# Rests of the down projection's operands on one engine, with GpSimd's sums held behind them

**Profiler page.** How to read it: one execution, slowest core, us unless ns; L and a number is a source line. 1 busy time by engine, 2 the same in 40 slices (tenths; PEclk the granted TensorE clock), 3 DMA queues, 4 the chain that set the end, 5 groups by cost and what they waited for, 6 DMA issues and landing times.

```text
span 3405.3 us, 43528 instructions
## 1 busy us (share of the span) xinstructions
PE 3307.8 (97%) x16884; PEld 2669.4 (78%) x16884; DVE 2155.5 (63%) x3125; ACT 1135.6 (33%) x2070; POOL 1547.7 (45%) x910
## 2 busy tenths in 40 slices
PE   8999999999999999999999989999999999999997
PEld 7778778778778989677888877789886778888775
DVE  5777655777657143878676665631458876667556
ACT  2230451230442000655333344510027543334443
POOL 4435324435324433126565665544330466566553
PEclk9999999999999999999999999999999999999998
DMA  4112103112101111003322253311110222324532
GB/s 156 44 43 68 59 26 92 38 38 79 59 26 44 54 40 63 13 13 129 112 100 104 93 219 136 121 44 50 38 63 7 85 92 97 115 99 171 196 126 80
DMA packets 98883, 275.16 MB, mean 81 GB/s; under 512 B 22912, under 2 KB 23296, under 8 KB 89216
## 3 DMA queue, kind: packets, MB, share of 16 engines
q1 hardware_dynamic: 76448, 241.20, 20.1%
q10 hardware_dynamic: 22240, 31.27, 2.9%
HBM read 214.24 MB, written 58.98 MB: 80 GB/s over the span
## 4 chain that ended last, share of the span: by engine, by line
PE 79%; DVE 9%; issue 8%; POOL 2%; ACT 1%; DMA 1%; ACTq 0%; POOLq 0%; DVEq 0%
PE ps L939 33%; PE ps L1411 32%; PE ps L973 5%; DVE sl_r L2677 2%; PE ps L1093 2%; PE ps L1133 2%; PE ps L1064 2%; POOL w_lo L726 1%; POOL w_hi L723 1%; DVE st L2015 1%; PE ps L988 0%; DVE in_lo L2005 0%; PE ps L1315 0%; DVE xt L1996 0%; PE ps L1311 0%
## 5 line engine op out<-in xcount | busy, mean ns | idle before, releaser
L1411 PE MATMUL ps<-sl_r,sl_r 128*128 128x512 f32 x5544 | 1282.4, 393 | 36.2 <-DVE sl_r L2677 30.8
L1411 PEld LDWEIGHTS ps<-sl_r,sl_r 128*128 128x128 f32 x5544 | 1047.2, 190 | 270.0 <-issue 30.3
L723 POOL TENSOR_TENSOR w_hi<-w_raw,ones_r 128x512 fp32r<-128x512 f32 x220 | 279.1, 1268 | 1091.9 <-PE ps L939 1018.3
L939 PE MATMUL ps<-in_hi,w_hi 128*128 128x512 f32 x1920 | 613.9, 401 | 16.6 <-DVE in_lo L2005 9.6
L939 PE MATMUL ps<-in_hi,w_lo 128*128 128x512 f32 x1920 | 599.5, 393 | 0.0
L939 PE MATMUL ps<-in_lo,w_hi 128*128 128x512 f32 x1920 | 598.1, 393 | 0.0
L939 PEld LDWEIGHTS ps<-in_hi,w_hi 128*128 128x128 f32 x1920 | 347.8, 189 | 109.9 <-issue 44.3
L939 PEld LDWEIGHTS ps<-in_lo,w_hi 128*128 128x128 f32 x1920 | 359.0, 188 | 81.3 <-issue 5.7
L939 PEld LDWEIGHTS ps<-in_hi,w_lo 128*128 128x128 f32 x1920 | 357.4, 188 | 79.6 <-issue 5.8
L813 POOL TENSOR_TENSOR sl_r<-sl,sl_r 128x1024 fp32r<-128x1024 f32 x92 | 247.4, 2702 | 313.2 <-ACT sl_r L1775 300.4
L726 POOL TENSOR_TENSOR w_lo<-w_raw,w_hi 128x512 fp32r<-128x512 f32 x220 | 336.2, 1528 | 17.3
(11 more groups left out here) (235 smaller groups left out, 4340.6 us busy)
## 6 DMA issues: line engine op xcount, KB each, us to landing
w_raw<-w_in SPq DMA_DIRECT2D x136, 512.0 KB, 3.3
raw_pair<-w_ffn SPq DMA_DIRECT2D x68, 1024.0 KB, 5.1
sl<-op_kept SPq DMA_DIRECT2D x70, 512.0 KB, 5.3
op_kept<-sl SPq DMA_DIRECT2D x44, 512.0 KB, 3.0
op_kept<-st SPq DMA_DIRECT2D x22, 512.0 KB, 2.7
x_put_away<-xt SPq DMA_DIRECT2D x16, 512.0 KB, 7.8
xt<-x_put_away SPq DMA_DIRECT2D x16, 512.0 KB, 6.5
op_kept<-st SPq DMA_DIRECT2D x22, 256.0 KB, 2.0
```

The source lines that it names most:

```text
L723: pool.tensor_tensor(w_hi[:, j, cols], w_raw[:, j, cols], ones[:, 0:1].broadcast_to([P, HALF]), ALU.mult).then_inc(pool_own, 1)
L939: last = pe.matmul(ps[:, (2 * j if bank is None else bank) + h, :], w[:, w_slot, (w_k + k) * P:(w_k + k + 1) * P], part[:, k0 + k, h * HAL ...
L1411: last = pe.matmul(ps[:, to[name], :], ring(sl_r, p, wp[w])[:, k * P:(k + 1) * P], part, start=(name in ("P1", "P5") and k == 0 and wp is ...
```

**Starting point.**

| | before |
|---|---|
| median of 3 runs | 3409.59 us (3406.78 to 3411.47) |
| the profiled execution | 3407.07 us, span 3405.3 us |
| granted TensorE clock, mean | 0.991 |
| TensorE (PE) busy | 3307.8 us, 97% of the span |
| VectorE (DVE) busy | 2155.5 us, 63% |
| ScalarE (ACT) busy | 1135.6 us, 33% |
| GpSimd (POOL) busy | 1547.7 us, 45% |
| L1411, the feed-forward matmuls | 5544 matmuls, 1282.4 us busy |

**Task.**

```python
D_MODEL = 1024; DEPTH = 2; SEQ = 1024
FFN_HIDDEN = 2816                      # 22 chunks of 128
for l in range(DEPTH):
    ...                                # norm, retention and attention, h = h + mix @ w_out[l]
    u = rmsnorm_2(h, ffn_norm[l])
    h = h + (jax.nn.silu(u @ w_gate[l]) * (u @ w_up[l])) @ w_down[l]
return rmsnorm_2(h, final_norm)
```

**Patch.** All rests of the down projection's operands are made by VectorE; before, GpSimd made B11 and B21 of each group, and B22 of the first. Their order among VectorE's work is another, and ScalarE rounds in another order. GpSimd's weight sums of the pair after a border's first pair start only when the last rest (T4, second half) is made. The last chunk pair's combinations (`make_ops`) go from pair 22 to pair 23, into slots of their own, and the transfers which keep them in HBM follow.

```diff
 W_LO = {"A22": (4, 0), "A11": (4, 1), "A12": (1, 1), "S1": (5, 0), "S3": (5, 1), "S2": (6, 0), "S4": (6, 1)}
 G_SLOT, T_SLOT = 48, 49
-DOWN_RING = (RING[0], (48, 9, 10, 11, 51, 17, 18))
+DOWN_RING = (RING[0], (48, 9, 10, 11, 49, 17, 18))
 LAST_SLOTS = {"B11": (30, 31, 32), "T1": (34, 35, 36), "T2": (38, 39, 40), "B21": (33, 37, 41), "T3": (42, 43, 44),
-              "B22": (45, 19, 49), "T4": (50, 46, 47)}
+              "B22": (45, 19, 51), "T4": (50, 46, 47)}
+SQUARES = (None, 12, 13, 14, 15, 20, 21)
 OPERANDS = tuple(x for _, _, x in PRODUCTS)
+OP_SLOTS = ((7, T_SLOT), (3, 2))
 KEPT_AT = {"B11": 0, "B21": 1, "B22": 2, "T1": 3, "T3": 4, "T2": 5, "T4": 6}
-SQUARES = (None, 12, 13, 14, 15, 20, 21)
-ON_POOL = (("B11", "B21", "B22"), ("B11", "B21"), ("B11", "B21"))
 LAST_ORDER = (0, 4, 1, 5, 2, 6, 3, 7)
...
-def lo_index(g, op, h, pool):
-
-    ops = [x for x in OPERANDS if (x in ON_POOL[g]) == pool]
-    before = sum(2 * len([x for x in OPERANDS if (x in ON_POOL[f]) == pool]) for f in range(g))
-    return before + 2 * ops.index(op) + h + 1
+def half_made(g, op, h):
+
+    return 2 * len(OPERANDS) * g + 2 * OPERANDS.index(op) + h + 1
...
                 else:
                     to = op_kept[l, 2 * i - 1:2 * i + 1, j].rearrange("a p n -> p a n")
-                    of = (st[:, 22, :], sl[:, 7, :], sl[:, T_SLOT, :])[i - 1].rearrange("p (a n) -> p a n", a=2)
+                    of = (st[:, 22, :], sl[:, OP_SLOTS[j == HC // 2 - 1][0], :], sl[:, OP_SLOTS[j == HC // 2 - 1][1], :])[i - 1].rearrange("p (a n) -> p a n", a=2)
                 sp.dma_start(to, of).then_inc(kept[i].handle, 16)
...
                     elif q == NP - 2 and l + 1 < DEPTH:
                         load(pair, False)
-                    if q == HC:
-                        for i in range(1, 4):
-                            keep_operand(l, HC // 2 - 1, i)
                     if is_last(q):
...
                     elif q == HC:
-                        sp.wait_ge(kept[2].handle, kept[2].at(1, l, 16 * HC // 2))
+                        sp.wait_ge(kept[2].handle, kept[2].at(1, l, 16 * (HC // 2 - 1)))
                         load_x(1)
                         load_x(2)
+                    elif q == HC + 1:
+                        for i in range(1, 4):
+                            keep_operand(l, HC // 2 - 1, i)
+                        for i in (2, 3):
+                            sp.wait_ge(kept[i].handle, kept[i].at(1, l, 16 * HC // 2))
                         load_x(3)
...
                     pool.wait_ge(pair_lo.handle, pair_lo.at(1, l, 2 * HC + 2))
-                    pool.wait_ge(ops_made.handle, ops_made.at(1, l, HC))
-                    pool.wait_ge(kept[0].handle, kept[0].at(1, l, 16 * HC // 2))
+                    pool.wait_ge(gated.handle, gated.at(1, l, HC))
                 w = width_of(p)
...
                     lo, hi, source = ring(sl_r, p, (1, 1))[:, 0:w], ring(sl_r, p, (1, 0))[:, 0:w], raw[:, 3 * HALF:3 * HALF + w]
                 pool.tensor_tensor(lo, source, hi.bitcast(F32), ALU.subtract).then_inc(pair_lo.handle, 1)
-
-            def down_rest(l, g, op):
-
-                i = OPERANDS.index(op)
-                for h in range(2):
-                    pool.wait_ge(down_hi.handle, down_hi.at(1, l, 14 * g + 2 * i + h + 1))
-                    pool.tensor_tensor(down_part(sl_r, g, op, h, True), down_part(sl, g, op, h, True),
-                                       down_part(sl_r, g, op, h, False).bitcast(F32), ALU.subtract
-                                       ).then_inc(down_lo_pool.handle, 1)
...
                         sums(l, HC)
                         sums_lo(l, HC)
-                        down_rest(l, 0, "B11")
-                        sums(l, HC + 1)
-                        for p in range(HC + 1, NP + 1):
+                        for p in range(HC + 1, NP):
+                            rest_of_down(l, p, 0)
                             if is_first(p - 1):
-                                for op in ON_POOL[group_of(p - 1)][1:]:
-                                    down_rest(l, group_of(p - 1), op)
-                                    if op == "B21" and p - 1 > HC:
-                                        sums(l, p)
-                            if p == NP:
-                                break
-                            rest_of_down(l, p, 0)
-                            if is_last(p - 1):
-                                down_rest(l, group_of(p), "B11")
+
+                                pool.wait_ge(down_lo.handle, down_lo.at(1, l, half_made(group_of(p - 1), "T4", 1)))
+                                sums(l, p)
                             rest_of_down(l, p, 1)
...
                             if is_first(p) and k % 2 == 0:
-                                g, on_pool = group_of(p), x in ON_POOL[group_of(p)]
-                                rest = down_lo_pool if on_pool else down_lo
-                                pe.wait_ge(rest.handle, rest.at(1, l, lo_index(g, x, k // 2, on_pool)))
+                                pe.wait_ge(down_lo.handle, down_lo.at(1, l, half_made(group_of(p), x, k // 2)))
                             for wp, xp in ((W_HI, X_HI), (W_HI, X_LO), (W_LO, X_HI)):
...
                 carry(p, 1)
                 pair_rounded(p + 1, 1)
-                carry(p, 2)
                 pair_rounded(p + 1, 2)
                 pair_rounded(p + 1, 3)
+                carry(p, 2)
                 down_rounded(0, "B11")
+                down_rounded(0, "T1")
                 carry(p, 3)
-                down_rounded(0, "T1")
                 down_rounded(0, "T2")
+                down_rounded(0, "B21")
                 gate_tanh(p)
-                down_rounded(0, "B21")
                 for p in range(HC, NP):
                     g, n = group_of(p), 2 * (p - NP + KC // 2)
-                    carry(p, 0)
                     if is_first(p):
                         down_rounded(g, "T3")
                     if n > 0:
                         next_squares(n - 2)
                         if l + 1 < DEPTH:
                             next_hi(n - 2)
-                    if p > HC and p + 1 < NP:
+                    carry(p, 0)
+                    if is_first(p):
+                        down_rounded(g, "B22")
+                    elif p + 1 < NP:
                         pair_rounded(p + 1, 2)
                     carry(p, 1)
                     if is_first(p):
-                        down_rounded(g, "B22")
+                        down_rounded(g, "T4")
+                    carry(p, 2)
+                    if is_first(p):
+                        pair_rounded(p + 1, 2)
                     if n > 0:
                         act.wait_ge(x_added.handle, x_added.at(1, l, 2 * (p - HC)))
                         if l + 1 < DEPTH and p < NP - 1:
                             next_hi(n - 1)
                         next_squares(n - 1)
-                    carry(p, 2)
-                    if p == HC:
-                        pair_rounded(p + 1, 2)
-                    if is_first(p):
-                        down_rounded(g, "T4")
                     if is_last(p):
                         down_rounded(g + 1, "B11")
+                        down_rounded(g + 1, "T1")
                     if p + 1 < NP:
                         pair_rounded(p + 1, 3)
                     carry(p, 3)
                     if is_last(p):
-                        down_rounded(g + 1, "T1")
+                        down_rounded(g + 1, "T2")
                     if p + 1 < NP:
                         pair_rounded(p + 1, 0)
-                    if is_last(p):
-                        down_rounded(g + 1, "T2")
-                    if p + 1 < NP:
                         pair_rounded(p + 1, 1)
...
                 def make_ops(j):
-                    u, t13, t24 = flat(st, 21, 2), sl[:, 7, :], sl[:, T_SLOT, :]
+                    u = flat(st, 21, 2)
+                    t13, t24 = (sl[:, slot, :] for slot in OP_SLOTS[j == HC // 2 - 1])
                     h0a, h0b, h1a = u[:, 0:HALF], u[:, HALF:S], u[:, S:S + HALF]
-                    if j:
+                    if 0 < j < HC // 2 - 1:
                         dve.wait_ge(kept[2].handle, kept[2].at(1, l, 16 * j))
-                    else:
+                    elif j == 0:
                         dve.wait_ge(x_away[7].handle, x_away[7].at(1, l, 16))
...
                     if p % 2 == 0:
                         make_ops(p // 2 - 1)
+                    if p == HC - 1:
+                        down_rest(0, "B11")
+                        down_rest(0, "T1")
                     join(p)
-                down_rest(0, "T1")
                 down_rest(0, "T2")
+                down_rest(0, "B21")
                 hidden(HC - 1)
                 for p in range(HC, NP):
                     g, n = group_of(p), 2 * (p - NP + KC // 2)
+                    if is_first(p):
+                        down_rest(g, "T3")
+                        down_rest(g, "B22")
                     if p > HC:
```

(23 more changed lines are left out.)

**Predicted.** TensorE, busy for 97% of the span, was taken to bound the kernel. Savings by layer of 8.45 - 2.5, 5.0 - 0.5 and 2.6 - 0.5 us made 12.5 us, twice that 25 us: 3385 us, between 3376 and 3398 us.

**Outcome.** The kernel now needs 1.2% less time.

The changed kernel takes 3369.01 us (median of 4 runs, 3366.59 to 3370.98) against 3410.53 us before in the same comparison: a ratio of 0.9878, 95% interval 0.9861 to 0.9896, or 41.5 us less. The range on record, 3376 to 3398 us, does not hold it: the direction was right, the size too small.

The account below looks back on a forecast made before the run.

Parts of the forecast that it names:

- this mechanism: At the borders VectorE and GpSimd slow each other: a gate step takes 3.42 us, or 1.23 us with less GpSimd work.
- the bound of what could be won: Feed-forward matmuls: TensorE idles 36.2 us, 30.8 us of it ending with an operand's rest, nearly all the change can win.
- a forecast of 25 us: Idle time won at the borders of both layers: 12.5 us a layer, twice that 25 us.
- the third border's term: Third border of each layer: some 2.6 us of waits left from the 30.8 us, less 0.5 us expected to stay.
- What was left over: Waits expected to stay: 1 to 4 us at the first border (2.5 in the sum), about 0.5 us at each other.
- The feared other side: At all six borders, the chain from T4's last rest through the sums ends some 3 to 4 us too late.
- The 3418 us: Kernel time if that chain ends late at all six borders, on top of some remaining waits; chance of slower 0.05.
- The last combinations later: Moving the last combinations costs nothing, since their results are read two groups later.

**Why the prediction had the direction right and the size too small.**

**Main cause.** The kernel became 41.5 us faster mainly because VectorE's rests at the six borders, where the operands of a new group are rounded and split, run almost without GpSimd's work beside them, so that TensorE gets its operands in time. With GpSimd's part of the rests put back the kernel took 3388.0 us, and with only GpSimd's weight sums put back early it took 3387.6 us, against 3369.0 us. In the second case the programs of the other engines were the same, and at the first border of layer one four of VectorE's rests went from 4.62 to 9.04 us. The prediction named this mechanism, and it holds. The Trainium skill, in "SBUF — State Buffer", section "Who interferes with whom", says that a VectorE instruction with two SBUF inputs contends with a GpSimd instruction that reads SBUF; the subtractions here are of that kind, and this trace agrees: a rest of 128x1024 elements takes about 1.2 us alone and up to 3.4 us beside GpSimd.

**The step that failed: the bound of what could be won.** The prediction took TensorE's recorded idle time, 36.2 us in all and 30.8 us behind the rests, as nearly all that the change can win, and so put at nothing what the busy time of the same matmuls could lose. The waits did end (36.2 to 8.1 us, so 28.1 us against a forecast of 25 us), but the same 5544 matmuls also became busy for 15.7 us less (1282.4 to 1266.7), and that is most of what the forecast missed. Most of that busy time was lateness in another dress: after the long wait of 5.64 us the granted clock was 0.50 from 2000 to 2005 us, so half of full speed, 1.2 GHz, and the matmuls ran slowly while the next rests were being made. With the long waits of the kernel before filled with matmuls that nobody reads, the granted clock was 1.00 in the windows where it had been 0.50 to 0.75, and the useful matmuls were busy for 9.7 us less; yet the time was 3409.4 us against 3409.0 us, because TensorE then waited for the next operands instead. So with the clock held, TensorE went some 46 us without useful work in the feed-forward part (25.2 us idle and 20.5 us of fillers), not 36 us.

The other 6.0 us of the 15.7 (1272.7 to 1266.7) fit the number of stops, by an estimate from the traces. Six matmuls between two waits were busy for 1.62 us at a granted clock of 1.00, while 645 in a row took 146.69 us, which is 1.36 us for six; so a stop adds some 0.26 us of busy time. These matmuls waited 34 times in the kernel with the fillers and 13 times in the kernel after, and 21 stops at 0.26 us make 5.5 us. No run changed the number of stops alone.

A smaller slip is in the third border's term, which the prediction had as a remainder of 2.6 us a layer: its two waits in layer one were 2.13 and 0.99 us, 3.1 us together.

The Trainium skill, in "TensorE: Matmul & The Clock Gate", section "What's actually happening", says that a gate passes the array 1.2 or 2.4 GHz by how busy TensorE has been; this trace agrees, with 0.50 behind the wait of 5.64 us and 1.00 once it was filled. In its section "HAM oscillation — how this bites in real kernels" it counts the time at the lower clock, times one half, as extra wall time; here the measurement decides otherwise, since the next operands were late at either clock, and restoring the clock gained no time that could be measured.

**What was left over: about as forecast, a little less.** The prediction left 1 to 4 us at the first border, 2.5 us in its sum, and 0.5 us at each other. In layer one the first border keeps 1.40 us for a rest and 0.48 us for the held sums in the next pair; the second has no recorded wait, and behind the third, in its second pair, there is one of 0.82 us, which ends with a copy on ScalarE. In layer two 0.58 and 0.51 us are left at the first border and nothing behind it.

**The held sums.** The feared other side, sums that end 3 to 4 us too late for the next pair at every border, did not come: the wait for them is 0.48 us in layer one and 0.51 us in layer two, at the first border alone. The 3418 us named for that case needs more than the late sums: six times 3 to 4 us on 3385 us make 3403 to 3409 us, and the rest stands for remaining waits that the prediction gave no size. With the sums put back early the kernel took 18.6 us more, so holding them is needed for the gain.

**The last combinations later.** The prediction counted their move from pair 22, the first pair of the down projection, to pair 23 as free and gave it no gain of its own. No cost of it shows, and it seems to gain: with the combinations back in pair 22, ahead of two operands' rests, the kernel took 3374.1 us, 5.1 us more. The intervals of the two kernels overlap, but TensorE then waits 3.97 us in layer one and 3.19 us in layer two, where 1.40 and 0.58 us were left.

**What to carry to other kernels.**

Where an engine waits often and runs at a lower clock in between, its recorded idle time is too small a bound for what earlier operands can win: compare its matmuls' busy time in that stretch with an undisturbed one as well. Of two engines that slow each other, give the work that the critical engine waits for to one of them, and hold back what the other could do later; here undoing the hold alone cost as much as undoing the move alone (18.6 and 19.0 us). Before a low clock is blamed for time, fill the wait: the clock can come back and the time stay.

**What the runs showed of the hardware that was not expected.**

The lower clock cost nothing measurable here: with the long waits filled with unread matmuls, the useful ones lost 9.7 us of busy time, and the kernel's time stayed the same (ratio 1.0004, 95% interval 0.9994 to 1.0014). And waits much shorter than the 5.64 us one had slow matmuls behind them: the kernel before ran at a granted clock of 0.75 between 2160 and 2165 us, just behind a wait of 2.13 us.
